# Pooling map and channel factors folded into the output weight once on the chip

## What was changed

For each tile the two pooling matmuls and the two ScalarE scalings are gone. VectorE writes the pooled differences straight into `yT` chunks 4 and 5: it reads its fp32 sources by residue (every fourth element) and writes runs. In the first own tile's mixed slot a step `fold` is done four times: TensorE multiplies the pooling map (transposed, scaled by ScalarE once to bf16) with chunk 4 or 5 of each half of the output weight in its ring buffer, ScalarE copies the product back over that chunk, and a 256 KB DMA for each half ("foldkeep") stores the two new chunks to the DRAM scratch for later tiles. `wout` waits for the folds and the pooled differences; reloads of the ring buffer wait for the store.

```diff
                         a_tr(j + 1, c)
                         if c == 3 and j + 2 < NT:
                             w.extend([("xa", j + 2, 0), ("xa", j + 2, 1)])
-            if g in (46, 49):
+            if g == 46:
                 w.extend(pool)
                 pool = []
-                w.append(("poolmm", j, (g - 46) // 3))
+                if first:
+                    w.extend(("fold", i, ch) for i in range(2) for ch in range(2))
+                    w.extend(("foldkeep", i) for i in range(2))
         flush()
 
     w.append(("banks", "wide", 0))
...
         S1 = sb("S1", [128, 16 + TOK], F32)
         S2 = sb("S2", [128, 16 + TOK], F32)
         tmp = [sb(f"tmp{i}", [128, TOK], F32) for i in range(NTMP)]
-        dT = sb("dT", [128, 2, TOK], BF16)
         yT = sb("yT", [128, 8, TOK], BF16)
         E1 = sb("E1", [128, 8, 2, 128], BF16)
         E16 = sb("E16", [128, 8, 4, 128], BF16)
...
         gb_fin = sb("gb_fin", [128, D], F32)
         kmT = sb("kmT", [128, 2, 256], BF16)
         vmA = sb("vmA", [128, 2, 2 * 192], BF16)
-        wpool = sb("wpool", [128, 2, 128], BF16)
+        wpool = sb("wpool", [128, 2, 128], F32)
+        wpool_s = sb("wpool_s", [128, 2, 128], BF16)
         csm_t = sb("csm_t", [128, 8], F32)
         cpc_t = sb("cpc_t", [128, 2, 16], F32)
         ident = sb("ident", [128, 128], BF16)
...
+        s_fold = [sem(f"fold_kept{i}") for i in range(2)]
...
-        relu_done, v_done, ypool_done = sem("relu_done"), sem("v_done"), sem("ypool_done")
+        relu_done, v_done, wpool_done, fold_done = sem("relu_done"), sem("v_done"), sem("wpool_done"), sem("fold_done")
...
                 pool_at[a] = tick(pool_done)
             elif kind == "margin0":
                 tick(pool_done)
-            elif kind == "poolmm":
-                next_bank(step, (ypool_done, tick(ypool_done)))
+            elif kind == "fold":
+                next_bank(step, (fold_done, tick(fold_done)))
                 mm_at[step] = tick(mm_done)
             elif kind == "wout":
                 j, tc, ch = a
...
                                                    rhs=P[:, i, :].rearrange("p (a b) -> p a b", a=4), start=False,
                                                    stop=(final and i == 3), skip_group_check=True)
                     ins.then_inc(pv_done, 1)
-                elif kind == "poolmm":
-                    j, ch = a
-                    pe.wait_ge(s_consts, 48)
-                    pe.wait_ge(pool_done, pool_at[j, len(pool_steps(j)) - 2])
-                    group(step, bank_of[step][:].rearrange("p (r c) -> p r c", r=4), [(wpool[:, ch, :], by_residue(dT[:, ch, :]))])
+                elif kind == "fold":
+                    i, ch = a
+                    slot, landed = piece_slot[("wout", NHALO, 0, i), P_WOUT + i]
+                    pe.wait_ge(*landed)
+                    pe.wait_ge(wpool_done, 2)
+                    w = ring[slot][:].rearrange("p (k c) -> p k c", k=8)
+                    group(step, bank_of[step][:], [(wpool_s[:, ch, :], w[:, 4 + ch, :])])
                 elif kind == "wout":
                     j, tc, ch = a
                     slot, landed = piece_slot[step, P_WOUT + ch]
                     pe.wait_ge(*landed)
                     pe.wait_ge(y_done, y_at[j, 11])
-                    pe.wait_ge(ypool_done, 2 * (j - NHALO + 1))
+                    pe.wait_ge(pool_done, pool_at[j, len(pool_steps(j)) - 2])
+                    pe.wait_ge(fold_done, 4)
                     w = ring[slot][:].rearrange("p (k c) -> p k c", k=8)
                     group(step, bank_of[step][:], [(yT[:, k, tc * 128:(tc + 1) * 128], w[:, k, :]) for k in range(8)])
                 elif kind == "ff1":
...
                     act.wait_ge(rc_done, rc_at[j, hd] - 1)
                     nc.scalar.activation(out=rc[lo:lo + 64, :], in_=rc[lo:lo + 64, :], func=AF.Exp,
                                          scale=-1.0).then_inc(rc_done, 1)
-                elif kind == "poolmm":
-                    j, ch = a
+                elif kind == "fold":
+                    i, ch = a
+                    slot = piece_slot[("wout", NHALO, 0, i), P_WOUT + i][0]
+                    if i == 0 and ch == 0:
+                        act.wait_ge(s_consts, 48)
+                        for c in range(2):
+                            nc.scalar.activation(out=wpool_s[:, c, :], in_=wpool[:, c, :], func=AF.Copy,
+                                                 scale=csm_t[:, 1 + c:2 + c]).then_inc(wpool_done, 1)
                     act.wait_ge(mm_done, mm_at[step])
-                    nc.scalar.activation(out=yT[:, 4 + ch, :], in_=bank_of[step][:], func=AF.Copy,
-                                         scale=csm_t[:, 1 + ch:2 + ch]).then_inc(ypool_done, 1)
+                    nc.scalar.copy(out=ring[slot][:].rearrange("p (k c) -> p k c", k=8)[:, 4 + ch, :],
+                                   in_=bank_of[step][:]).then_inc(fold_done, 1)
                 elif kind == "ff1":
                     act.wait_ge(mm_done, mm_at[step])
                     if tmp_free[step] is not None:
...
                 if name[:3] == "fix":
                     return nc.vector.tensor_tensor(out=src[p0:p0 + 64, 16:32], in0=src[p0:p0 + 64, 16:32],
                                                    in1=cpc_t[p0:p0 + 64, ch, :], op=ALU.mult)
-                return nc.vector.scalar_tensor_tensor(out=dT[p0:p0 + 64, ch, :], in0=src[p0:p0 + 64, 16:W],
-                                                      scalar=csm_t[p0:p0 + 64, 3 + ch:4 + ch], in1=Uc[p0:p0 + 64, 16:W],
+                return nc.vector.scalar_tensor_tensor(out=yT[p0:p0 + 64, 4 + ch, :].rearrange("p (r c) -> p r c", r=4), in0=by_residue(src[p0:p0 + 64, 16:W]),
+                                                      scalar=csm_t[p0:p0 + 64, 3 + ch:4 + ch], in1=by_residue(Uc[p0:p0 + 64, 16:W]),
                                                       op0=ALU.mult, op1=ALU.subtract)
 
             nc.vector.memset(U[:], 0.0).then_inc(init_done, 1)
...
                     j, i = a
                     dve.wait_ge(proj_done, u_last[j])
                     dve.wait_ge(pool_done, pool_at[a] - 1)
+                    if j > NHALO:
+                        dve.wait_ge(mm_done, mm_at["wout", j - 1, 3, 1])
                     pool_op(j, *pool_steps(j)[i]).then_inc(pool_done, 1)
                 elif kind in ("wout", "ff2"):
                     j, tc, ch = a[0], a[-2], a[-1]
...
                 elif kind == "keep":
                     sp.wait_ge(s_whalo[a[0]], 16)
                     nc.sync.dma_start(out=sc[P_WIN + a[0]], in_=ring[HSLOT[a[0]]][:]).then_inc(s_conv[P_WIN + a[0]], 16)
+                elif kind == "foldkeep":
+                    i = a[0]
+                    slot = piece_slot[("wout", NHALO, 0, i), P_WOUT + i][0]
+                    sp.wait_ge(fold_done, 2 * i + 2)
+                    nc.sync.dma_start(out=sc[P_WOUT + i][:, 2048:3072], in_=ring[slot][:, 2048:3072]).then_inc(s_fold[i], 16)
                 elif kind == "ring":
                     n = a[0]
                     slot, piece = n % NRING, RING_SEQ[n]
+                    for i in range(2):
+                        if n >= NRING and RING_SEQ[n - NRING] == P_WOUT + i or piece == P_WOUT + i and n > RING_SEQ.index(piece):
+                            sp.wait_ge(s_fold[i], 16)
                     sp.wait_ge(s_conv[piece], 16)
                     if NRING <= n < NRING + 3:
                         sp.wait_ge(s_conv[RING_SEQ[n - NRING]], 16)
...
     wp = f(w_pool)[0]
     wpool = np.zeros((128, 2, 128), np.float32)
     for ch in range(2):
-        wpool[0:64, ch, 0:64] = wp[2 * ch]
-        wpool[64:128, ch, 64:128] = wp[2 * ch + 1]
+        wpool[0:64, ch, 0:64] = wp[2 * ch].T
+        wpool[64:128, ch, 64:128] = wp[2 * ch + 1].T
     ps = f(pool_scale)[0]
     wins = (2, 4, 8, 16)
     shared = dict(w_in=f(w_in)[0], w_mem_kv=f(w_mem_kv)[0], w_out=f(w_out)[0], w_ff1=f(w_ff1)[0], w_ff2=f(w_ff2)[0],
```

## What the kernel has to compute

```python
d = causal_multiscale_pool(u)      # trailing mean over 2/4/8/16 tokens minus the token, (B, S, 4, 64)
y_pool = jnp.einsum('bsgc,gce->bsge', d, w_pool[i]).reshape(B, S, D_POOL) * pool_scale[i]
y = jnp.concatenate([y_attn, y_pool, y_mem], axis=-1)      # 512 + 256 + 256 channels
x = x + y @ w_out[i]
```

## Where the time went without the edit

| what | value |
|---|---|
| time, median of 3 runs | 1652.73 us (1652.19 to 1655.1) |
| the profiled execution: span of its slowest core | 1656.6 us (cores from 1646.3 to 1656.6 us) |
| PE (TensorE matmul) busy | 1571.8 us, 95% |
| VectorE (DVE) busy | 939.8 us, 57% |
| ScalarE (ACT) busy | 748.3 us, 45% |
| PE's share of the chain that ended last | 85% (DMA 5%, ACT 4%, DVE 3%, issue 3%) |
| granted TensorE clock, mean of each core | 0.979 to 0.983 |

### One profiled run, no edit

How to read it: one execution, slowest core, us unless ns; L and a number is a source line. 1 busy time by engine, 2 the same in 40 slices (tenths; PEclk the granted TensorE clock), 3 DMA queues, 4 the chain that set the end, 5 groups by cost and what they waited for, 6 DMA issues and landing times.

```text
span 1656.6 us, 30213 instructions; the slowest of 8 cores (1646.3 to 1656.6 us)
## 1 busy us (share of the span) xinstructions
PE 1571.8 (95%) x10000; PEld 768.9 (46%) x10000; DVE 939.8 (57%) x1525; ACT 748.3 (45%) x1481; POOL 59.5 (4%) x103
## 2 busy tenths in 40 slices
PE   3997789999999999999999999999999999999997
PEld 1454434444445444454455444554455444444443
DVE  3656554555666564655575565655475565555434
ACT  2434723445345553555255643556255534463312
POOL 1000000000000000000000000000000010000000
PEclk9998689999999999999999999999999999999999
DMA  9999999997655567644845467446846475224542
GB/s 208 233 195 197 181 151 216 187 178 191 209 140 190 156 192 214 169 145 147 251 141 190 151 204 203 160 122 189 244 139 174 133 230 185 103 103 174 184 151 102
DMA packets 111187, 291.14 MB, mean 176 GB/s; under 512 B 48320, under 2 KB 70080, under 8 KB 88384
## 3 DMA queue, kind: packets, MB, share of 16 engines
q1 hardware_dynamic: 79248, 225.68, 44.7%
q0 software_dynamic: 31792, 63.54, 20.2%
HBM read 278.09 MB, written 39.85 MB: 192 GB/s over the span
## 4 chain that ended last, share of the span: by engine, by line
PE 85%; DMA 5%; ACT 4%; DVE 3%; issue 3%; SPq 0%; ACTq 0%; DVEq 0%; POOL 0%; POOLq 0%
PE mm L685 31%; PE mm L834 25%; PE sc L685 10%; PE ob L685 5%; PE ob L783 5%; PE sc L760 4%; DMA ring<-wscratch 4%; PE ob L795 2%; PE tp L717 1%; DVE hb L940 1%; ACT P L873 1%; PE ob L774 1%; ACT tmp L896 1%; DVE aT L1020 1%; DMA cpc_t<-cpc 1%
## 5 line engine op out<-in xcount | busy, mean ns | idle before, releaser
L834 PE MATMUL mm<-ring,aT 128*128 128x512 bf16 x2048 | 481.6, 381 | 14.9 <-DMA ring<-wscratch 9.8
L685 PE MATMUL mm<-h2T,ring 128*128 128x512 bf16 x2080 | 486.3, 379 | 2.4 <-ACT yT L890 1.9
L873 ACT ACTIVATE P<-sc 128x512 bf16<-128x512 f32 x480 | 260.3, 597 | 238.0 <-PE sc L760 237.2
L1020 DVE TENSOR_TENSOR aT<-tmp 128x512 bf16<-128x512 f32 x256 | 177.1, 692 | 240.6 <-ACT tmp L896 239.3
L834 PEld LDWEIGHTS mm<-ring,aT 128*128 128x128 bf16 x2048 | 194.4, 98 | 229.2 <-issue 34.7
L685 PEld LDWEIGHTS mm<-h2T,ring 128*128 128x128 bf16 x2080 | 194.7, 98 | 207.0 <-issue 8.3
L896 ACT ACTIVATE tmp<-mm 128x512 f32<-128x512 f32 x256 | 152.8, 597 | 292.5 <-PE mm L685 284.1
L1016 DVE TENSOR_TENSOR x<-x,mm 128x512 f32<-128x512 f32 x264 | 181.3, 687 | 169.7 <-PE mm L834 161.1
L994 DVE TENSOR_TENSOR P<-P,E 128x512 bf16<-128x512 bf16 x448 | 183.8, 423 | 61.6 <-ACT P L873 54.0
L783 PE MATMUL ob<-P,Vd 128*128 128x128 bf16 x1280 | 125.6, 228 | 13.5 <-DVE P L994 8.5
L852 ACT ACTIVATE tmp<-x 128x1024 bf16<-128x1024 f32 x78 | 82.5, 1057 | 117.5 <-DVE x L1016 108.5
(11 more groups left out here) (113 smaller groups left out, 1139.1 us busy)
## 6 DMA issues: line engine op xcount, KB each, us to landing
ring<-wscratch SPq DMA_DIRECT2D x173, 1024.0 KB, 7.0
wscratch<-w_ff POOLq DMA_DIRECT2D x16, 1024.0 KB, 70.5
out<-x POOLq DMA_DIRECT2D x31, 512.0 KB, 6.5
x<-xh SPq DMA_DIRECT2D x28, 512.0 KB, 20.2
xa<-xh POOLq DMA_DIRECT2D x21, 512.0 KB, 7.0
x<-xh POOLq DMA_DIRECT2D x19, 512.0 KB, 9.3
Vd<-Vd SPq DMA_DIRECT2D x33, 192.0 KB, 7.0
xa<-xh SPq DMA_DIRECT2D x12, 512.0 KB, 15.6
```

Source lines behind the costliest of these rows:

```text
L685: ins = nc.tensor.matmul(out_ap, lhsT=l, rhs=r, start=(i == 0), stop=(i == len(pairs) - 1))
L834: ins = nc.tensor.matmul(bank_of[step][:], lhsT=aT[:, fl, tc * 128:(tc + 1) * 128], rhs=w, start=(fl == 0), stop=(fl == 7))
L873: nc.scalar.activation(out=P_of[k][:], in_=bank_of[k][:].rearrange("p (a b) -> p a b", a=4), func=AF.Exp, bias=bias).then_inc(exp_done, 1)
L1020: nc.vector.tensor_tensor(out=aT[:, a[2], :], in0=rt[:], in1=rt[:], op=ALU.mult).then_inc(square_done, 1)
```

## Expected

TensorE bounds the seven steady mixed slots; in the first, ScalarE, VectorE and waits share the bound. Sum: 1652.7 - 8.5 (steady slots) + 1 (first slot) = 1645.2, so 1645 us, range 1640 to 1651.

## Timing with the edit

New time over old: 0.995, so faster.

The changed kernel takes 1645.87 us in the median (1642.62 us at the lowest), the kernel before 1652.73. The ratio is 0.995 with an interval of 0.9934 to 0.9967, which is 5 to 11 us less. The profiled execution spans 1644.7 us on its slowest core, where the one before had 1656.6.

What follows compares the result with a forecast made beforehand.

Steps and rivals of the forecast that it cites:

- -8.5 us for the seven slots: Seven steady mixed slots: 14 pooling matmuls give 7 to 8.5 us, scaling waits perhaps half of 1.9 us; about 8.5 us gained.
- +1 for the first: First mixed slot: matmuls and scaling waits go, folds come in; ends even or 2 us worse, entered as +1 us.
- 0.5 to 0.6 us for a pooling matmul: Steady slots: gain per removed pooling matmul, since part of the bank waits it covered will show again.
- the waits behind the scalings: Steady slots: TensorE's waits for ScalarE's scalings give up to 1.9 us, perhaps half of it net.
- the pipeline's overlap: Steady slots: a 0.61 us pooling matmul doesn't cost less merely for overlap, though eight dense ones take 0.24 us each.
- even or 2 us worse: First slot's outcome: 1.2 us of matmuls and 3.5 us of waits go, about 2 us of folds and 3 to 5 of waiting come.
- The fold: First slot: four fold matmuls, 0.4 to 0.6 us each (about 2 us), plus 3 to 5 us of waiting.
- the other term: First slot: two pooling matmuls (1.2 us) and 3.5 us of waits for their scalings go.
- VectorE's reads by residue: VectorE's differences: unlikely to cost, as a PSUM read in that order takes 0.68 us and the engine is 57% busy.
- The slower case: Strided SBUF reads at twice 0.75 us delay masks, folds wait at lowered clock, bank waits return: 1656 us; slower given 0.05.

## Afterwards

### Why the prediction was right

**What made the kernel faster: the pooling matmuls and their ScalarE scalings left slots in which TensorE hardly stops, 1.5 us a slot.** The time fell from 1652.73 to 1645.87 us (ratio 0.995, interval 0.9934 to 0.9967); 1645 was forecast. A slot here is the stretch between two output projections, in which a tile's attention is interleaved with feed-forward matmuls. Seven of them at 1.5 us are 10.5 us, the first slot (no feed-forward work) gives 3.2 back, 7.3 remain. Two unused matmuls put back into each slot made a steady slot 1.33 us longer and the kernel 9.4 us slower, with no ScalarE work behind them.

**That the number fits so well is partly luck.** The forecast added -8.5 us for the seven slots and +1 for the first; the profiles show about -10 and +3.2. The two terms were about 2 us off each, in opposite directions.

**The steady slots: mechanism right, size too small.** The prediction took 0.5 to 0.6 us for a pooling matmul and about 1 us in all for the waits behind the scalings, 8.5 us for seven slots. A pooling matmul cost 0.88 us at its first place in a slot and 0.43 at its second, together 9.2 us in seven slots. The waits behind the scalings made the remaining 0.15 us a slot, 1 us in all, as forecast. The prediction also argued that the pipeline's overlap takes nothing off the matmul's 0.61 us; it does, 0.43 is what it held the stream for. The rest at the first place was the turn of the two PSUM banks. An extra group takes the bank that is free, and the group behind it must wait for the bank that VectorE is still emptying (0.27 us on record as a wait, the rest covered by the matmul). A shorter extra matmul, reading in runs, cost 0.88 there too. The prediction saw such a wait (0.86 us from a pooling matmul to the next group) but counted 0.5 to 0.6 us, since part of it would show again; at the first place it didn't.

**Matmuls and scalings can't be priced one by one.** With the matmuls alone gone and the scalings kept, a steady slot was 0.8 us shorter; with both gone, 1.5. Read in the other order, two unused matmuls put into the changed kernel (all its transposes on TensorE) cost 1.33, which leaves 0.15 for the scalings. The 0.7 us scaling stands in ScalarE's queue ahead of the normalisation of an attention head, and TensorE then waits 0.89 us instead of 0.25 for that head's bank. With the pooling matmuls in place TensorE is held back by them already, and of the scalings a single wait of 0.22 us shows.

**The first slot: "even or 2 us worse" was 3.2 worse.** The fold was even a little cheaper than forecast: 3 to 5 us of waiting and about 2 of matmuls were counted, and without the folds the slot was 4.3 us shorter. The step that failed is the other term, the 4.7 us (two matmuls, 3.5 us of waits for their scalings) that were to go. A kernel with neither pooling matmuls, scalings nor folds had a first slot of 72.0 us, just 1.2 under the 73.3 of the kernel before. Two unused matmuls put into this slot did not lengthen it at all (76.3 us with and without). TensorE is busy for only 49 of the 73 us, and the waits change places: in the mean of the cores 3.4 us of waits for the scalings went, and the waits for VectorE's masked exponents grew from 9.8 to 11.7. The same view of waits was good for a forecast in the steady slots and not here.

**VectorE's reads by residue: right that they cost no time, but one of two reasons was wrong.** The prediction took from a read of a PSUM bank in that order (0.68 us) that an SBUF read would hardly be longer. It was, 1.15 us instead of 0.75. The other reason, an engine that is 57% busy, held: no cost of the longer operation is seen. The first slot without folds was shorter than before although it had these operations, and the slots after it lost 1.5 us with them; a cost of some tenths in the first slot is not ruled out. The 12.3 us more of VectorE's busy time lie beside TensorE's work.

**The slower case did not come.** It joined doubled VectorE reads that delay masks with folds at a lowered clock, for 1656 us. The reads grew by half, and no run shows a mask delayed by them; the folds did run at a lowered clock (0.52 of full speed from 195 to 200 us on core 7, where they are) but cost only 4.3 us.

**What the two profiles show beyond that is not the change's.** The mean span of the cores fell by 14.7 us between them, twice the 6.9 us of the timed runs' medians. Of this, 8.1 us lie in the second slot, where cores of one execution differ by up to 13.5 us. TensorE waited there for weights for 9.3 us in the mean of the cores before and 5.0 after, and lost 4.7 and 1.5 us to a lowered clock: the differences, 4.3 and 3.2, are 7.5 of the 8.1. The waits are not the change's: with all transposes on TensorE the kernel before waited 3.8 us for weights there and the changed kernel 3.8 as well. The lowered clock went with the waits: the cores that waited longest had it. What is left for the change in the second slot is, by this estimate, 0.6 to 1.0 us, so the 10.5 us for seven slots may be 0.5 to 0.9 too high.

### What to carry to other kernels

Price what is taken from a full engine by "start of the next group with it, less start of the next group without it", at each place where it stands: it holds both the stream's time and the turn of the shared banks, and the two places here differ by a factor of two. In a stretch where several engines take turns, don't add up the waits that go away; here 4.7 us of matmuls and waits taken from such a stretch shortened it by 1.2. Compare executions by stretches that repeat on all cores, and set aside those in which the cores differ, before a difference in the span is put down to a change.

### What the hardware showed that was not expected

**Reads with a step.** VectorE's operation with two fp32 sources in SBUF went from 0.75 to 1.15 us when it read every fourth element (16 bytes apart). The same order read from one PSUM source took 0.68 us. Advanced Engine Details and Errata of the Trainium skill, section SBUF Cachelines, says that SBUF has lines of 16 bytes and that a read needs two hits on a line to run at full speed. The 1.15 us agree with that rule, since every element read is on a line of its own. TensorE reading bf16 elements 8 bytes apart does hit a line twice, and yet the matmul took 0.61 us instead of 0.38 and held the stream for 0.43 us instead of 0.21. Here the measurement goes against the rule.

**A wait for DMA costs more than its length.** In the second slot of the kernel before, core 1 waited 9.8 us for weights and core 5 waited 3.2; core 1's slot was 11.3 us longer, not 6.6. The granted clock accounts for the rest. Of core 1 and then core 5 (length, busy us of PE, PEld, DVE, ACT and POOL, PEclk, DMA share, GB/s):

```profile
260.00:290.00 30.00, 26.13 (x186) 12.79 (x184) 17.64 (x31) 12.14 (x24) 0.01 (x1) 0.94 1.05 220
...
320.00:350.00 30.00, 26.79 (x191) 13.34 (x190) 15.26 (x27) 12.36 (x24) 0.84 (x1) 0.94 1.03 202
```

```profile
260.00:290.00 30.00, 28.73 (x217) 14.43 (x216) 19.93 (x36) 13.23 (x26) 0.00 (x0) 1.00 1.03 230
...
320.00:350.00 30.00, 30.00 (x238) 15.63 (x238) 18.08 (x33) 15.51 (x30) 0.83 (x1) 1.00 1.01 212
```

Core 1's waits of 3.9 and 3.2 us fall in these two windows, and a third of 2.7 us in 350 to 380 us, with the same PEclk of 0.94. A mean of 0.94 between the levels of 1.2 and 2.4 GHz is 12% of the window, 3.6 us, at the lower one, and half of that, 1.8 us, is lost. Three times 1.8 are 5.4 us, where 4.7 were to be explained. On core 5, with no wait over 1.5 us, the clock stayed at the upper level through the slot. A wait is not the only thing that goes with a lower clock: on another chip the kernel before (with all transposes on TensorE) ran with a granted clock of 0.81 from 227 to 242 us on a core that waited only 0.3 us for weights in the whole slot. What lowered it there no run shows.
